# Gate/up weight loads spread over the output projection, two more weight places, and another order of the first units

**Profile.** The page is one execution under the profiler, slowest core; times in us unless marked ns, Lnnn a source line. Parts: engine busy times, 40 slices in busy tenths (PEclk is TensorE's granted clock), DMA queues, the critical chain, the costliest instruction groups (busy, mean ns, idle before and its releaser), DMA issues.

```text
span 2533.2 us, 45695 instructions; the slowest of 8 cores (2518.9 to 2533.2 us)
## 1 busy us (share of the span) xinstructions
PE 2408.1 (95%) x18175; PEld 1488.2 (59%) x18175; DVE 894.9 (35%) x1758; ACT 514.4 (20%) x925; POOL 231.3 (9%) x407
## 2 busy tenths in 40 slices
PE   5899999999899999999988999999999999999699
PEld 4655885596454444445654665565556566666355
DVE  2452125314563111111356444444444410003453
ACT  5221024203422111111444100000001011112321
POOL 1010014322530000000000000000000000000000
PEclk9999999999999999999998999999999999999899
DMA  9122612791593244543364777777778654445973
GB/s 239 70 59 48 109 36 35 116 152 29 90 156 73 59 99 81 101 88 73 90 168 133 147 182 175 176 182 183 176 175 188 167 113 96 98 96 153 241 164 88
DMA packets 112130, 310.46 MB, mean 123 GB/s; under 512 B 10994, under 2 KB 48882, under 8 KB 98546
## 3 DMA queue, kind: packets, MB, share of 16 engines
q0 software_dynamic: 40144, 163.66, 37.5%
q1 hardware_dynamic: 60386, 126.04, 15.4%
q10 hardware_dynamic: 11392, 17.83, 1.9%
HBM read 407.63 MB, written 63.50 MB: 186 GB/s over the span
## 4 chain that ended last, share of the span: by engine, by line
PE 84%; DMA 5%; DVE 5%; issue 2%; ACT 2%; POOL 0%; DVEq 0%; SPq 0%; ACTq 0%; POOLq 0%
PE ps L907 24%; PE ps L936 11%; PE ps L641 5%; PE ps L819 5%; PE ps L831 5%; PE ps L824 5%; PE ps L688 4%; PE ps L959 3%; PE ps L869 3%; PE ps L516 2%; PE ps L836 2%; PE ps L489 2%; PE ps L401 2%; PE ps L625 2%; DMA big<-fsc 2%
## 5 line engine op out<-in xcount | busy, mean ns | idle before, releaser
L907 PE MATMUL ps<-big 128*128 128x368 bf16 (+1 forms) x4224 | 663.9, 318 | 7.8 <-ACT big L1265 7.8
L907 PEld LDWEIGHTS ps<-big 128*128 128x128 bf16 x4224 | 408.8, 98 | 266.9 <-issue 39.1
L936 PE MATMUL ps<-big 128*128 128x368 bf16 (+1 forms) x2112 | 324.9, 317 | 0.0
L936 PEld LDWEIGHTS ps<-big 128*128 128x128 bf16 x2112 | 206.7, 98 | 118.2 <-issue 0.4
L1305 ACT ACTIVATE big<-big 128x352 f32<-128x352 f32 (+1 forms) x132 | 66.6, 504 | 576.8 <-DVE big L1904 576.7
L1906 DVE TENSOR_TENSOR big<-ps,big 128x352 f32<-128x352 f32 (+1 forms) x132 | 70.6, 535 | 226.7 <-PE ps L907 226.7
L641 PE MATMUL ps<-big 128*128 128x128 bf16 (+1 forms) x2304 | 134.1, 219 | 0.7 <-issue 0.7
L959 PE MATMUL ps<-big 128*128 128x368 bf16 (+1 forms) x768 | 130.1, 323 | 2.9 <-ACT big L1321 2.9
L1784 DVE TENSOR_TENSOR big<-big,ps 128x512 f32<-128x512 f32 (+1 forms) x48 | 25.5, 532 | 303.4 <-PE ps L831 303.4
L641 PEld LDWEIGHTS ps<-big 128*128 128x128 bf16 (+1 forms) x2304 | 129.8, 99 | 2.9 <-issue 0.9
L869 PE MATMUL ps<-big 128*128 128x368 bf16 (+1 forms) x768 | 120.6, 320 | 7.6 <-ACT big L1294 7.6
(11 more groups left out here) (296 smaller groups left out, 2552.9 us busy)
## 6 DMA issues: line engine op xcount, KB each, us to landing
big<-wgu_t POOLq DMA_DIRECT2D x44, 1024.0 KB, 9.7
big<-sC SPq DMA_DIRECT2D x64, 512.0 KB, 5.0
CS<-big SPq DMA_DIRECT2D x64, 512.0 KB, 5.7
big<-wmg_t POOLq DMA_DIRECT2D x16, 1792.0 KB, 11.4
big<-wdn_t POOLq DMA_DIRECT2D x16, 1408.0 KB, 10.3
big<-x SPq DMA_DIRECT2D x16, 1024.0 KB, 11.7
big<-sC POOLq DMA_DIRECT2D x64, 256.0 KB, 6.6
big<-wpg_t POOLq DMA_DIRECT2D x16, 576.0 KB, 9.7
```

Source lines behind the costliest of these rows:

```text
L907: ins = pe.matmul(bank(bb + half, n), w[:, 16 * half + kc, :], L.h2T[:, kc, t0:t0 + n], start=kc == 0, stop=kc == 15)
L936: ins = pe.matmul(bank(it % 6, n), L.wdt[b % 4][:, kc, :], L.actc[c][:, kc, :], start=kc == 0, stop=kc == 43)
```

**Starting point.**

| what | before |
|---|---|
| time, median of 3 runs | 2534.07 us (2531.23 to 2850.62) |
| the profiled execution's own time | 2534.71 us |
| its span on the slowest core (core 7) | 2533.2 us |
| spans of the 8 cores | 2518.9 to 2533.2 us |
| TensorE (PE) busy | 2408.1 us, 95% of the span |
| VectorE / ScalarE busy | 894.9 us (35%) / 514.4 us (20%) |
| chain that ended last, by engine | PE 84%, DMA 5%, DVE 5%, issue 2%, ACT 2% |
| gate/up matmuls (L907) | 4224, from 1327.9 to 2036.9 us |
| output projection matmuls (L869) | 768, from 1196.0 us |
| one gate/up load (`wgu_t`), issue to landing | 9.7 us median over all 44 |

**Task.**

```python
merged = g_a * (a @ w_pa) + g_b * (bm @ w_pb)
x  = x + _rmsnorm(merged @ w_out, g_post_mix)       # output projection, x1
h2 = _rmsnorm(x, g_pre_ffn)
f  = (silu(h2 @ w_gate) * (h2 @ w_up)) @ w_down     # gate/up units, then down
x  = x + _rmsnorm(f, g_post_ffn)
# also: C_new = decay * C + k^T v for 16 samples x 4 heads (the state updates, 64 of them)
```

**Modification.** The four first loads wait for output units 16, 18, 20 and 22, where they waited for 16, 17, 18 and 19. Two more places, for blocks 4 and 5 alone, lie over the ends of tiles that the output projection has finished with; their loads wait for that, and for gate/up units 0 and 2. The order of the first units becomes: blocks 0 to 3 on chunk 0, blocks 0 to 3 on chunk 1, blocks 4 and 5 on chunk 0, then on chunk 1, then chunk 2 on blocks 2, 3, 0, 1, 4, 5; from block 6 on it is as before. The last norm's column sums move from unit 8 to unit 11, and two scratch tiles (`acc2`, `sqa`) trade places.

```diff
+NEARLY = NW + 2
-GU_SEQ = [(fc, c) for c in range(3) for fc in range(NW)] + [(fc, c) for fc in range(NW, 44) for c in range(3)]
+GU_SEQ = [(fc, c) for fcs in (range(NW), range(NW, NEARLY)) for c in range(2) for fc in fcs] \
+    + [(fc, 2) for fc in (2, 3, 0, 1, 4, 5)] + [(fc, c) for fc in range(NEARLY, 44) for c in range(3)]
+GU_FIRST = [min(i for i, u in enumerate(GU_SEQ) if u[1] == c) for c in range(3)]

+def gu_slot(fc):
+    return fc if fc < NEARLY else fc % NW
+
+def gu_next(fc):
+    if NW <= fc < NEARLY:
+        return None
+    k = fc + NW if fc + NW >= NEARLY else fc + 2 * NW
+    return k if k < 44 else None

-        L.acc1, L.acc2, L.sqa, L.sqb = prs[0], prs[1], prs[2], prs[3:5]
+        L.acc1, L.sqa, L.acc2, L.sqb = prs[0], prs[1], prs[2], prs[3:5]
-        L.wgu = [A.view(a_wo + i * 8192, [128, 32, 128], BF16) for i in range(NW)]
+        L.wgu = [A.view(a, [128, 32, 128], BF16) for a in [a_wo + i * 8192 for i in range(NW)] + [a_w1 + 512, a_w1 - 7680]]
+        assert a_w1 - 7680 >= ac_at[0] + 20 * 704

 # TensorE, gate/up
-        w = L.wgu[fc % NW]
+        w = L.wgu[gu_slot(fc)]
-            pe.wait_ge(*at("wgu%d" % (fc % NW), fc))
+            pe.wait_ge(*at("wgu%d" % gu_slot(fc), fc))
-                if fc == 0 and half == 0 and kc % 2 == 0:
+                if it == GU_FIRST[c] and half == 0 and kc % 2 == 0:
                     pe.wait_ge(*at("out_act", "h2T", c, kc // 2))
-        if it == 8:
+        if it == 11:
             pe.wait_ge(*at("out_dve", "rs2", 1))
             norm2(2, 7)
 # ScalarE (rsqrt of rs2[2]) and VectorE (mean_eps of rs2[2]): it == 8 becomes it == 11
 # VectorE
-        if it in (0, 4, 8):
+        if it in GU_FIRST:
             dve.wait_ge(*at("out_act", "rs2", c))

 # GpSimd's queue
-    for q in range(4):
-        pool.wait_ge(*at("out_pe", "y", 16 + q))
-        pool.dma_start(out=flat(L.wgu[q]), in_=L.wgu_t[q]).then_inc(*landed("wgu%d" % q, q))
+    def gu_load(fc):
+        pool.dma_start(out=flat(L.wgu[gu_slot(fc)]), in_=L.wgu_t[fc]).then_inc(*landed("wgu%d" % gu_slot(fc), fc))
+
+    for fc in range(NW):
+        pool.wait_ge(*at("out_pe", "y", 16 + 2 * fc))
+        gu_load(fc)
+    pool.wait_ge(*at("out_pe", "y", 23))
+    for fc in range(NW, NEARLY):
+        pool.wait_ge(*at("gu_pe", 1, 2 * (fc - NW)))
+        gu_load(fc)
-        if c == 2 and fc + NW < 44:
+        if c == 2 and gu_next(fc):
             pool.wait_ge(*at("gu_pe", 1, it))
-            pool.dma_start(out=flat(L.wgu[fc % NW]), in_=L.wgu_t[fc + NW]).then_inc(*landed("wgu%d" % (fc % NW), fc + NW))
+            gu_load(gu_next(fc))
```

**Estimate beforehand.** TensorE, busy for 95% of the span, was taken to set the time. Of 24.3 us at stake, 10.5 for chunk 2 and 9.5 of the remaining 13.8 gave 20 us off 2534.07: 2514 us, between 2504 and 2527.

**After the run.** The kernel now needs 0.5% less time.

| | before | after |
|---|---|---|
| time, median | 2534.25 us (5 runs, lowest 2531.23) | 2523.99 us (5 runs, lowest 2517.08) |
| ratio | 1 | 0.995, 95% interval 0.9926 to 0.9974 |
| the profiled execution's own time | 2534.71 us | 2520.44 us |
| spans of the 8 cores | 2518.9 to 2533.2 us | 2505.5 to 2518.8 us |

The change is worth 0.5%, some 13 us by the ratio and 10 us by the medians of all runs. It stays within 2%.

A forecast was written before the change was run, and what follows sets the result against it.

The forecast's parts named there:

- the wait for chunk 2: TensorE's 7.8 us stop until chunk 2's h2T is written; predicted to go whole, 10.5 us with the slower clock.
- The strongest way to a slower time: Four refills in units 12 to 15 meet state updates, two loads meet chunk 2's xT; about 2546 us, no separate chance.
- The other half of that path: Two more loads run into chunk 2's xT pieces, part of the slower case of about 2546 us.
- the term for the spacing: Early gate/up loads about 10 us apart fill 0.57 of the DMA engines; xT loop nearly keeps pace; 9.5 of 13.8 us.
- the 4.4 us wait at the column sums: TensorE's stop ahead of the column sums at the start of gate/up; predicted to shrink with the lag behind it.
- the wait in the output projection: TensorE's 7.6 us stop until ScalarE has emptied a bank, traced to a transfer; counted among the stops at stake.
- the slower clock before: Granted clock of 0.81 and 0.76 after TensorE's stops, a predicted loss of 1.8 and 2.7 us.

**Why the prediction was right in its range and too hopeful in its middle.**

The prediction was 2514 us, 20 us less than before, between 2504 and 2527. The kernel took 2523.99 us, some 13 us less by the ratio.

**The main cause.** The gain comes from the later start of chunk 2. Before, TensorE reached chunk 2's first gate/up unit after eight units and waited 8.0 us (mean of the cores) for its h2T tiles; with twelve units ahead of it those tiles are there. The new order with the loads released as before gave a ratio of 0.9945 (0.991 to 0.998), against 0.995 (0.9926 to 0.9974) for the whole change. The spacing of the loads alone gave 0.9988 (0.9966 to 1.0009), which can't be told from nothing in the time.

The two halves add up in the traces. In the stretch from the first output-projection matmul to the first state update (mean of eight cores, us):

| | loads one unit apart | loads two units apart |
|---|---|---|
| chunk 2 after eight units | 230.3 (before) | 228.4 |
| chunk 2 after twelve units | 220.0 | 218.3 (after) |

The order is worth 10.3 us (230.3 - 220.0) and the spacing 1.8 to 1.9 us (220.0 - 218.3, 230.3 - 228.4).

**Right: the wait for chunk 2.** The prediction counted the 7.8 us wait and 2.7 us of slower clock behind it, 10.5 us, as gone whole. The order alone took 10.3 us off the stretch. This term by itself gives 2523.6 us (2534.07 - 10.5), and that is why the range held although the other term failed.

**Right: off-path work stays off the path.** The strongest way to a slower time was that four refills of weights in units 12 to 15 meet the state updates. They do meet: on core 2 they are issued between 1399.5 and 1414.3 us, while the DMA share is 0.91 to 1.00 from 1400 to 1420. But TensorE has no wait of its own between 1380 and 1500 us; the state tiles are fetched three ahead, and each refilled block is needed several units later. The other half of that path, the loads of blocks 4 and 5 that run into chunk 2's xT pieces, cost little: the stops ahead of column sums were 14.8 us with them and 14.3 us with the spacing alone, where these loads are absent.

**Wrong: the term for the spacing.** The prediction said that loads 10 us apart fill 0.57 of the DMA engines, so that the three-buffer xT loop nearly keeps pace, and counted 9.5 us (70% of 13.8 us of stops and lower clock). The spacing brought 1.9 us. The stops ahead of the first two gate/up units together were 14.6 us before (7.9 + 6.7) and 14.8 us after; the 4.4 us wait at the column sums, which was to shrink, took over all of the wait in the output projection. Of the 6.7 and 14.8 us, 2.1 us lie earlier, inside the output projection, and stand in both kernels, as the prediction said of 1.9 us of them; the stop at the start of gate/up itself grew from 4.6 to 12.7 us.

What was left out of that sum is the share of the xT and x1s transfers themselves. The kernel before shows it just ahead of the weight loads; DMA queues, core 7, 1240 to 1280 us (packets, MB, share of 16 engines):

```profile
q1 hardware_dynamic: 1904, 2.56, 23.1%
q10 hardware_dynamic: 2176, 2.88, 20.1%
...
x1s<-big ACTq DMA_DIRECT2D x8, 352.0 KB, 2.5
big<-xT SPq DMA_DIRECT2D x5, 352.0 KB, 3.1
```

q1 carries xT here and q10 x1s: 0.43 of the engines when the loop keeps pace. With the early loads cut to a quarter, where the loop also kept pace through the weight loads, the two took more still; core 5, 1285 to 1320 us:

```profile
q1 hardware_dynamic: 1934, 2.68, 29.3%
q10 hardware_dynamic: 1102, 2.87, 22.7%
q0 software_dynamic: 432, 0.79, 16.5%
```

So the demand, estimated from these rows, was 0.57 for the weights and 0.43 to 0.52 for the others, 1.00 to 1.09 together. Two units apart, the loads just fill what the loop leaves, with nothing to spare. What that does to single transfers is in the trace of the changed kernel; core 2, 1285 to 1330 us (KB each, median us from issue to landing):

```profile
q0 software_dynamic: 654, 4.83, 68.0%
q1 hardware_dynamic: 1389, 1.93, 14.1%
q10 hardware_dynamic: 864, 2.26, 12.9%
...
big<-wgu_t POOLq DMA_DIRECT2D x4, 1024.0 KB, 11.8
x1s<-big ACTq DMA_DIRECT2D x6, 368.0 KB, 7.1
big<-xT SPq DMA_DIRECT2D x6, 368.0 KB, 11.9
```

The weight loads took 0.68 of the engines here, and xT and x1s got 0.27 in place of 0.43 to 0.52. A load lands 11.8 us after its issue and the next is issued 10 us after it, so one is always in flight. An xT piece then takes 11.9 us in place of 3.1, an x1s store 7.1 in place of 2.5 (for pieces of 352 KB). A buffer of the loop holds both, one after the other, with three buffers for units of 5 us: 11.9 + 7.1 us, without the work between them, is above the 15 us that it has. The chain that led up to the stop shows two rounds of this, core 2 (start us, us):

```profile
1284.65 8.30 DMA x1s<-big
...
1293.02 11.05 DMA big<-xT
...
1309.05 7.01 DMA x1s<-big
...
1316.12 14.15 DMA big<-xT
```

These four transfers are 40.5 of the 51 us up to the column sums at 1335.80 us. The page "DMA: Bandwidth & Descriptors" of the Trainium skill says in "Queues, rings and completion order" that each DMA engine takes turns between the queues that have work, a packet at a time. The longer landing times fit that; no run here shows the turns themselves.

The lag of the loop is paid wherever TensorE first needs its result. With loads one unit apart the lag was early enough to stop the output projection; two units apart it came a little later, the output projection got through, and the column sums paid. With the early loads a quarter as large, the stops ahead of column sums were 2.7 us in place of 14.8 (0.6 in place of 12.7 at the start of gate/up), the granted clock stayed at 1.00, and the kernel took 2502.63 us (a single run): the contention still costs the changed kernel about 14.6 us (218.3 - 203.7 in the stretch). Whether the time of the DMA engines or the memory behind them runs short, these runs do not tell apart.

**Where the spacing's 1.9 us came from.** Little of it from the stops: with the spacing alone they add up to 22.0 us against 22.6. The rest is in the stretch without the stops, 206.4 us against 207.7, and 203.5 against 205.2 with the new order, for the same matmuls. The granted clock is seen to differ there, since one stop stands in place of two; that it is the whole of it is not shown. The prediction put the slower clock before at 4.5 us (1.8 + 2.7). Against the 201.0 us that the stretch took without its stops where the granted clock stayed at 1.00, with the quarter-size loads, it is up to 6.7 us.

**What to carry to other kernels.**

Before spreading a burst of transfers, add the share of the traffic that must run beside it, taken from a stretch where that traffic keeps pace; if the sum is near 1, as here at 1.00 to 1.09, a spread burst can become one long contention that only moves the wait to the next place that needs the data. Reordering units so that a late input is needed later removes its wait without touching the transfers, and here it was worth five times as much. When a change removes a wait, look for its length at the next synchronisation before booking it as a gain.

**What the runs showed of the hardware that was not expected.**

One long stop cost TensorE less time outside the stop than two shorter ones, and the granted clock is what is seen to differ. The whole stretch without its stops took 201.0 us where the granted clock stayed at 1.00 (203.7 - 2.7, the quarter-size loads). It took 203.5 us with one stop of some 13 us, 205.2 with two stops (203.0 to 204.0 and 204.2 to 206.1 over the cores, in the same order of units), and 207.7 with the third group of waits at chunk 2 as well. On core 2 after the change the clock was granted at 0.51 in the slice from 1330 to 1340 us, where TensorE was busy for 4.2 of 10 us, and at 1.00 in the next:

```profile
1330.00:1340.00 10.00, 4.20 (x10) 1.89 (x11) 5.94 (x10) 4.91 (x7) 0.00 (x0) 0.51 0.59 192
1340.00:1350.00 10.00, 10.00 (x69) 6.56 (x68) 5.44 (x11) 6.29 (x10) 0.39 (x1) 1.00 0.04 17
```

A mean of 0.51 is nearly the lower of the two levels (1.2 of 2.4 GHz) for the whole slice. On core 7 before, the slices from 1310 to 1350 us were granted 0.90, 0.76, 0.75 and 0.91, with the two stops among them.
